# The input stage's order of work, and the products' low parts on GpSimd

## The diff under test

Opening: the loads of units 1, 2 and 3 go to other places between the x tiles; ScalarE runs a Copy before the first tile is there; the order of high parts, squares, low parts and sums changes; TensorE takes unit 1's tiles between those of unit 0, and runs the statistics and their spread one unit later. Input stage: the decay rate is computed before the norm's statistics; the layer norm's statistics of v come before the LRU's products; the low parts of v's first two tiles and of all eight products go from VectorE to GpSimd, between its weight splits; the recurrences move one place ahead. The number of passes over data stays the same.

```diff
--- before.py
+++ after.py
@@ -32,7 +32,6 @@
 RAW = 6
 RING = 3
 UNIT = KT * P
-LAG = 5
 FIRST = UNIT // 2
 
 WARM_UP = 14
@@ -223,8 +222,8 @@
             sem(n) for n in ("gates_mm", "gate_sig", "ix_done", "tanh_done", "expm_done", "expm_root"))
         tr_mm, ln_var_done, ln_root, ln_norm, ln_affine, v_hi, v_lo = (
             sem(n) for n in ("tr_mm", "ln_var_done", "ln_root", "ln_norm", "ln_affine", "v_hi", "v_lo"))
-        sgu_masked, sgu_mm, sgu_free, gelu_u, gelu_g, y_prod, y_hi, y_lo = (
-            sem(n) for n in ("sgu_masked", "sgu_mm", "sgu_free", "gelu_u", "gelu_g", "y_prod", "y_hi", "y_lo"))
+        v_lo_dve, sgu_masked, sgu_mm, sgu_free, gelu_u, gelu_g, y_prod, y_hi, y_lo = (
+            sem(n) for n in ("v_lo_dve", "sgu_masked", "sgu_mm", "sgu_free", "gelu_u", "gelu_g", "y_prod", "y_hi", "y_lo"))
         up_free, conv_done, silu_done, prod_done, act_hi, act_lo = (
             [sem(f"{n}{layer}") for layer in range(2)]
             for n in ("up_free", "conv_done", "silu_done", "prod_done", "act_hi", "act_lo"))
@@ -287,11 +286,14 @@
             sp.dma_start(x[:, 0], x_in[:, 0]).then_inc(x_in_sem[0], 16)
             sp.dma_start(raw[:, 0, FIRST:], weights[0, :, FIRST:]).then_inc(raw_in[0], 16)
             for m in range(1, KT):
+                if m == 2:
+                    load_unit(1)
+                elif m == KT - 1:
+                    load_unit(2)
                 sp.dma_start(x[:, m], x_in[:, m]).then_inc(x_in_sem[m], 16)
-                if m in (5, 7):
-                    load_unit(m // 2 - 1)
+            load_unit(3)
             sp.dma_start(par[:, C_FFN:], params[:, C_FFN:]).then_inc(par_in, 16)
-            for c in range(3, RAW):
+            for c in range(4, RAW):
                 load_unit(c)
             sp.dma_start(relt[:], rel_rev).then_inc(rel_in, 16)
 
@@ -358,12 +360,26 @@
                                     ).then_inc(first_lo, 1)
             pool.wait_ge(w_hi, 1)
             nc.gpsimd.tensor_tensor(w0l[:, FIRST:], raw[:, 0, FIRST:], w0h[:, FIRST:], ALU.subtract).then_inc(w_lo, 1)
-            split_lo(1)
+            w1h, w1l = (w[:, 1].rearrange("p k c -> p (k c)") for w in (wh, wl))
+            pool.wait_ge(w_hi, 2)
+            nc.gpsimd.tensor_tensor(w1l[:, 0:FIRST], raw[:, 1, 0:FIRST], w1h[:, 0:FIRST], ALU.subtract
+                                    ).then_inc(first_lo, 1)
+            nc.gpsimd.tensor_tensor(w1l[:, FIRST:], raw[:, 1, FIRST:], w1h[:, FIRST:], ALU.subtract).then_inc(w_lo, 1)
             split_lo(2)
             nc.gpsimd.memset(maskt[:], MASKED).then_inc(maskt_done, 1)
             for c in range(3, U_AG0):
                 split_lo(c)
 
+            def v_split_lo(n):
+                pool.wait_ge(v_hi, n + 1)
+                nc.gpsimd.tensor_tensor(mxl[:, n], vg[:, n], mxh[:, n], ALU.subtract).then_inc(v_lo, 1)
+
+            def y_split_lo(s):
+                y = Y_ORDER[s]
+                pool.wait_ge(y_hi, s + 1)
+                nc.gpsimd.tensor_tensor(yl[:, y], (rec if y < MT_A else vg)[:, y % MT_A], yh[:, y],
+                                        ALU.subtract).then_inc(y_lo, 1)
+
             pool.wait_ge(raw_in[U_SGU % RAW], 16 * (U_SGU // RAW + 1))
             pool.wait_ge(w_lo, U_AG0)
             nc.gpsimd.memset(raw[CHUNK:P, U_SGU % RAW].rearrange("p (g i) -> p g i", g=GROUPS)[:, :, 0:CHUNK],
@@ -371,9 +387,24 @@
 
             pool.wait_ge(sgu_masked, 1)
             split_lo(U_AG0)
-            for c in range(U_SGU, 3 * RAW):
+            v_split_lo(0)
+            v_split_lo(1)
+            split_lo(U_SGU)
+            split_lo(U_AG1)
+            split_lo(U_AG1 + 1)
+            y_split_lo(0)
+            y_split_lo(1)
+            split_lo(U_AG1 + 2)
+            y_split_lo(2)
+            y_split_lo(3)
+            assert U_OUT == 3 * RAW
+            y_split_lo(4)
+            for m in range(1, MT_A):
+                split_lo(U_OUT + m - 1)
+                y_split_lo(4 + m)
+            for c in range(U_OUT + MT_A - 1, 4 * RAW):
                 split_lo(c)
-            with pool.Fori(0, UNITS // RAW - 3) as turn:
+            with pool.Fori(1, UNITS // RAW - 3) as turn:
                 for c in range(3 * RAW, 4 * RAW):
                     split_lo(c, turn)
 
@@ -433,23 +464,35 @@
 
             w0h = wh[:, 0].rearrange("p k c -> p (k c)")
             act.wait_ge(const_done, 3)
+            preload(ACT.Copy)
             act.wait_ge(first_in, 16)
             nc.scalar.activation(w0h[:, 0:FIRST], raw[:, 0, 0:FIRST], ACT.Copy).then_inc(first_hi, 1)
             act.wait_ge(gains_in, 16)
 
-            for m in range(KT + LAG):
-                if m < KT:
-                    act.wait_ge(x_in_sem[m], 16)
-                    norm_hi(0, m)
-                if m == 0:
-                    act.wait_ge(raw_in[0], 16)
-                    nc.scalar.activation(w0h[:, FIRST:], raw[:, 0, FIRST:], ACT.Copy).then_inc(w_hi, 1)
-                if m in (5, 7):
-                    split_hi(m // 2 - 1)
-                if m >= LAG:
-                    if m >= LAG + 2:
-                        square_free(0, m - LAG)
-                    norm_square(0, m - LAG, (m - LAG) % 2)
+            def first_tile(m):
+                act.wait_ge(x_in_sem[m], 16)
+                norm_hi(0, m)
+
+            def first_square(m):
+                if m >= 2:
+                    square_free(0, m)
+                norm_square(0, m, m % 2)
+
+            first_tile(0)
+            act.wait_ge(raw_in[0], 16)
+            nc.scalar.activation(w0h[:, FIRST:], raw[:, 0, FIRST:], ACT.Copy).then_inc(w_hi, 1)
+            first_tile(1)
+            split_hi(1)
+            first_tile(2)
+            first_tile(3)
+            for m in range(4, KT - 1):
+                first_square(m - 4)
+                first_tile(m)
+            first_square(3)
+            split_hi(2)
+            first_tile(KT - 1)
+            for m in range(4, KT):
+                first_square(m)
             act.wait_ge(lam_abs, 1)
             nc.scalar.activation(ln_tmp, ln_var, ACT.Exp, scale=-1.0).then_inc(lam_exp, 1)
             split_hi(U_AX + 3)
@@ -480,11 +523,11 @@
                 act.wait_ge(ix_done, m + 1)
                 nc.scalar.activation(expm[:, m], rec[:, m], ACT.Tanh, scale=lru_rate[:, m:m + 1]).then_inc(tanh_done, 1)
             split_hi(U_BU + 3)
+            act.wait_ge(ln_var_done, 1)
+            nc.scalar.activation(ln_rstd, ln_var, ACT.Sqrt).then_inc(ln_root, 1)
             for m in range(MT_A):
                 act.wait_ge(expm_done, m + 1)
                 nc.scalar.activation(expm[:, m], expm[:, m], ACT.Sqrt, scale=-1.0).then_inc(expm_root, 1)
-            act.wait_ge(ln_var_done, 1)
-            nc.scalar.activation(ln_rstd, ln_var, ACT.Sqrt).then_inc(ln_root, 1)
             split_hi(U_BU + 4)
             for n in range(4):
                 act.wait_ge(ln_affine, n + 1)
@@ -509,9 +552,11 @@
                 nc.scalar.activation(yh[:, Y_ORDER[s]], src[:, Y_ORDER[s] % MT_A], ACT.Copy).then_inc(y_hi, 1)
 
             split_hi(U_AG0 + 3)
-            for s in range(4):
-                split_y(s)
+            split_y(0)
+            split_y(1)
             split_hi(U_SGU + 3)
+            split_y(2)
+            split_y(3)
             gelu_gate(0)
             split_y(4)
             for m in range(1, MT_A):
@@ -726,16 +771,17 @@
             link(nc.vector.memset(acc[:], 0.0))
             link(nc.vector.memset(axp[:, 0:A_CONV - 1], 0.0))
 
-            for m in range(KT + LAG):
-                if m < KT:
-                    norm_lo(0, m)
-                if m >= LAG:
-                    norm_add(0, m - LAG, (m - LAG) % 2)
+            for m in range(4):
+                norm_lo(0, m)
+            for m in range(4, KT):
+                norm_add(0, m - 4, m % 2)
+                norm_lo(0, m)
+            for m in range(4, KT):
+                norm_add(0, m, m % 2)
             lam = par[:, C_LRU:C_LRU + 8 * MT_A].rearrange("p (m k) -> p m k", k=8)[:, :, 7]
             dve.wait_ge(par_in, 16)
             link(ts(lru_rate, lam, -1.0, None, ALU.mult))
             tt(ln_var, lam, lru_rate, ALU.max).then_inc(lam_abs, 1)
-            statistics(0)
 
             def decay_rate():
 
@@ -752,6 +798,9 @@
                 link(stt(lru_rate, ln_rstd, 2.0, lru_rate, ALU.mult, ALU.add))
                 ts(lru_rate, lru_rate, -8.0, None, ALU.mult).then_inc(rate_done, 1)
 
+            decay_rate()
+            statistics(0)
+
             def scaled_out(unit, dst):
 
                 index = unit if unit < U_GATES else unit - 1 if unit <= U_AG0 else unit - 2
@@ -782,22 +831,20 @@
             conv_lo(MT_A - 1)
             for m in range(MT_A):
                 scaled_out(U_BV + m, vg[:, m])
-            decay_rate()
             for m in range(MT_A):
 
                 dve.wait_ge(gate_sig, 2 * m + 2)
                 tt(axc[:, m], axc[:, m], expm[:, m], ALU.mult).then_inc(ix_done, 1)
-            for m in range(MT_A):
-
```

(67 more changed lines are left out.)

## The program it belongs to

```python
def rms_norm(x, g):
    y = xf * lax.rsqrt(jnp.mean(xf * xf, axis=-1, keepdims=True) + EPS)
    return (y * g.astype(jnp.float32)).astype(x.dtype)
...
def rglru_sgu_mixer(h, w_in, conv_w, conv_b, w_r, b_r, w_i, b_i, lam, ln_g, ln_b, w_s, b_s, w_out):
    z = h @ w_in
    a_x, a_g, b_u, b_v = jnp.split(z, 4, axis=-1)
    a_x = causal_dwconv(a_x, conv_w, conv_b)
    y_a = rg_lru(a_x, w_r, b_r, w_i, b_i, lam) * jax.nn.gelu(a_g)
    y_b = spatial_gating(jax.nn.gelu(b_u), jax.nn.gelu(b_v), ln_g, ln_b, w_s, b_s)
    return jnp.concatenate([y_a, y_b], axis=-1) @ w_out
...
# rg_lru: log_a = -LRU_C * r * softplus(-lam); a = exp(log_a)
#         u = sqrt(-expm1(2 * log_a)) * (i * x); h = scan of h = a * h + u
# spatial_gating: v = layer_norm(v); mixed = masked w_s @ v + b_s (blocks of 128); u * mixed
...
x = x + rglru_sgu_mixer(rms_norm(x, norm_ab[e]), ...)
x = x + conv_ffn(rms_norm(x, norm_ffn[layer]), ...)
# layer 1: x + chunk_band_attention(rms_norm(x), ...), x + conv_ffn(...); at the end rms_norm(x)
```

## The kernel as it stood

| | |
|---|---|
| median of 3 runs | 1150.55 us (1150.32 to 1150.84) |
| time of the profiled execution | 1149.86 us |
| its span in the profile | 1148.0 us |
| mean granted TensorE clock | 0.986 |
| busy: PE, DVE, ACT, POOL | 97%, 60%, 37%, 45% |
| idle of PE in the first 210 us waiting for x's low parts (L695) | 6.7 us, 4 waits |
| idle of PE there waiting for the products' low parts (L842) | 6.2 us, 2 waits |

### One profiled run, no edit

How to read it: one execution, slowest core, us unless ns; L and a number is a source line. 1 busy time by engine, 2 the same in 40 slices (tenths; PEclk the granted TensorE clock), 3 DMA queues, 4 the chain that set the end, 5 groups by cost and what they waited for, 6 DMA issues and landing times.

```text
span 1148.0 us, 15559 instructions
## 1 busy us (share of the span) xinstructions
PE 1116.6 (97%) x5215; PEld 921.9 (80%) x5215; DVE 687.7 (60%) x1091; ACT 430.2 (37%) x658; POOL 521.3 (45%) x401
## 2 busy tenths in 40 slices
PE   7999799999999999999999999999999999999996
PEld 5887588888888888778788888888888888887785
DVE  5879865766666652222667776675766666641113
ACT  5284343332223232323556565544232232232321
POOL 4444563544444445554333323274444444445552
PEclk8998899999999999999999999999999999999998
DMA  8282222332233223323233222132332232232302
GB/s 274 84 257 74 74 92 76 109 109 92 91 97 104 91 92 110 110 94 107 92 101 102 75 90 90 39 110 85 104 105 91 91 104 97 91 106 96 110 19 74
DMA packets 37589, 115.08 MB, mean 100 GB/s; under 512 B 4753, under 2 KB 7441, under 8 KB 37553
## 3 DMA queue, kind: packets, MB, share of 16 engines
q1 hardware_dynamic: 35376, 110.41, 29.2%
q10 hardware_dynamic: 2176, 4.19, 1.2%
HBM read 112.19 MB, written 6.59 MB: 103 GB/s over the span
## 4 chain that ended last, share of the span: by engine, by line
PE 34%; issue 33%; POOL 22%; DVE 1%; POOLq 0%; ACT 0%; DVEq 0%
POOL wl L346 12%; PE bank L1078 11%; PE bank L1079 11%; PE bank L1080 11%; POOL wl L345 10%; DVE x L1071 0%; PE bank L1264 0%; POOLq L343 0%; PE bank L1263 0%; PE bank L1311 0%; POOLq L376 0%; ACT wh L399 0%; PE bank L1303 0%; PE bank L1304 0%; PE bank L1125 0%
## 5 line engine op out<-in xcount | busy, mean ns | idle before, releaser
L345 POOL TENSOR_TENSOR wl<-raw,wh 128x512 fp32r<-128x512 f32 x191 | 253.8, 1329 | 600.3 <-ACT wh L399 600.3
L1078 PE MATMUL bank<-xh,wh 128*128 128x512 f32 x1008 | 397.0, 394 | 6.8 <-DVE xl L695 6.7
L1080 PE MATMUL bank<-xh,wl 128*128 128x512 f32 x1008 | 393.3, 390 | 0.0
L1079 PE MATMUL bank<-xl,wh 128*128 128x512 f32 x1008 | 393.2, 390 | 0.0
L399 ACT ACTIVATE wh<-raw 128x1024 fp32r<-128x1024 f32 x191 | 202.2, 1059 | 364.3 <-PE bank L1080 318.8
L346 POOL TENSOR_TENSOR wl<-raw,wh 128x512 fp32r<-128x512 f32 x191 | 265.5, 1390 | 0.0
L1078 PEld LDWEIGHTS bank<-xh,wh 128*128 128x128 f32 x1008 | 190.0, 188 | 49.4 <-DVE xl L695 7.9
L1080 PEld LDWEIGHTS bank<-xh,wl 128*128 128x128 f32 x1008 | 189.7, 188 | 40.2
L1079 PEld LDWEIGHTS bank<-xl,wh 128*128 128x128 f32 x1008 | 190.1, 189 | 37.9
L1078 PE MATMUL bank<-ah,wh 128*128 128x512 f32 (+1 forms) x357 | 136.2, 381 | 0.0
L1079 PE MATMUL bank<-al,wh 128*128 128x512 f32 (+1 forms) x357 | 134.4, 376 | 0.0
(11 more groups left out here) (195 smaller groups left out, 1114.9 us busy)
## 6 DMA issues: line engine op xcount, KB each, us to landing
raw<-weights SPq DMA_DIRECT2D x191, 512.0 KB, 3.3
bias_scratch<-ext_scratch SPq DMA_DIRECT2D x1, 4096.0 KB, 18.8
bias<-bias_scratch ACTq DMA_DIRECT2D x8, 512.0 KB, 3.6
x<-x_in SPq DMA_DIRECT2D x8, 256.0 KB, 5.9
out<-x SPq DMA_DIRECT2D x4, 384.0 KB, 3.0
raw<-weights SPq DMA_DIRECT2D x2, 256.0 KB, 3.4
out<-x SPq DMA_DIRECT2D x2, 256.0 KB, 2.2
lng<-ln_g SPq DMA_DIRECT2D x1, 256.0 KB, 9.6
```

Of the source, the lines that this page charges most:

```text
L345: nc.gpsimd.tensor_tensor(low[:, 0:FIRST], raw[:, c % RAW, 0:FIRST], high[:, 0:FIRST], ALU.subtract)
L1078: nc.tensor.matmul(dst, w_hi_part, m_hi, start=first, stop=False)
L1079: nc.tensor.matmul(dst, w_hi_part, m_lo, start=False, stop=False)
L1080: return nc.tensor.matmul(dst, w_lo_part, m_hi, start=False, stop=last)
```

## Measured

Run time stayed within half a per cent, down by 0.43%.

| | before | after |
|---|---|---|
| median, us | 1150.55 (1150.32 to 1151.36, 5 runs) | 1145.47 (1144.75 to 1147.43, 5 runs) |
| ratio to before | | 0.9957 (0.9944 to 0.9969) |
| the profiled execution: time, span, clock | 1149.86, 1148.0, 0.986 | 1147.43, 1145.5, 0.988 |
| busy POOL | 521.3 us | 535.7 us |

The kernel became 5.1 us faster, where 12.5 us were forecast. The profiled execution of the changed kernel is the slowest of its five, with a mean clock of 0.988 against 0.990 to 0.991 in the others; so its timeline shows less of the gain than the median (1148.0 and 1145.5 us of span, 2.5 us apart).

The account below looks back on a forecast made before the run. TensorE was taken to set the time; regaining 4.0 us in the opening, 4.5 before the gating and 4.0 at the output projection, 12.5 us in sum, gave 1138.0 us, between 1132.5 and 1144.5, with chance 0.94 of faster.

Parts of the forecast that it names:

- The opening: New opening fills TensorE's waits on late x tiles with unit 1's matmuls: 4.0 of 7.7 us regained.
- Ahead of the gating: Before the spatial gating, v's statistics run during VectorE's tanh wait and v's low parts are halved: 4.5 of 4.9 us.
- The output projection: Products' low parts leave VectorE's serial chain, with GpSimd becoming the next limit: 4.0 of 6.2 us regained.
- The warning about GpSimd: GpSimd holds weight low parts behind products and stretches VectorE's passes; TensorE waits three times about 5 us: 1153 us; slower 0.03.
- the third term: At the output projection, moving the products' low parts off VectorE's chain was to regain 4.0 of 6.2 us.

## Review

### Why the forecast of 12.5 us was wrong: one of its three terms held

The kernel became faster, by 5.1 us (ratio 0.9957, 0.9944 to 0.9969), where 12.5 us and at the least 6.1 us had been forecast. The forecast took TensorE as what sets the time and added what it would stop losing at three places: 4.0 us in the opening, 4.5 us ahead of the spatial gating, 4.0 us at the output projection.

**The main cause of the measured gain is the input stage.** With it alone, and the opening of before, the kernel took 1144.91 us (ratio 0.9948, 0.9935 to 0.9962), the whole gain. Within it the largest part is the earlier statistics of v together with v's low parts: putting these two back raised the changed kernel from 1145.47 to 1149.13 us, 3.7 us. What the input stage shortens is VectorE's chain. In the profile of the input stage alone the gating's first sum starts at 101.11 us in place of 103.16; from there to the end of TensorE's last wait at the output projection it is 33.2 us in place of 34.5; and behind that wait TensorE restarts at full clock (six matmuls in 1.51 us), where before it had run 2.7 us at half (six in 2.73 us), about 1.2 us lost. These are some 4.6 of the 4.7 us between the two spans (1148.0 and 1143.3 us).

**The opening: forecast 4.0 us, measured none.** With the opening alone the kernel took 1151.05 us, a ratio of 1.0002 (0.9993 to 1.0012). The waits did shrink (x's low parts from 6.7 to 4.0 us) and TensorE had units 0 and 1 done about 3.0 us earlier (25.4 in place of 28.4 us). What I left out: the same diff puts the norm's statistics behind five tiles of unit 2 and their spread behind three tiles of unit 3. So the statistics ran at 28.79 us where they had run at 28.41, and rstd was written at 34.90 us in place of 32.48 (in five profiles with this opening it came at 32.44 to 34.90 us, so at best no later than before, though units 0 and 1 were always done 3.0 us earlier or more). VectorE cannot empty a bank before rstd, and ScalarE makes unit 4's high part only behind rstd; TensorE, early, waited 1.52 us for unit 4 and 2.7 us in sum, and VectorE's chain began 2.4 us late. With the opening alone some of this was made good on the way: the gating's first sum was 0.6 us late, and so was the end of TensorE's last wait. With the statistics right behind units 0 and 1, their spread one unit earlier and the decay rate moved behind v's scaled outputs, rstd came at 29.77 us, those waits vanished, and the time fell by another 2.3 us to 1143.12 us; what each of these moves gave is not told apart. Not all passes of the opening were slower beside GpSimd's, as the prediction has it: ScalarE's high parts of x kept their length (0.70 us at 12.26 us beside one, 0.71 us at 15.37 us, where GpSimd idled), while VectorE's low parts took 0.74 us alone (14.72 us) and 1.77 us beside one (18.51 us). The step that failed is that tiles gained on TensorE in the opening were taken as gained at the end; I did not follow the one value, rstd, that everything behind it waits for.

**Ahead of the gating: forecast 4.5 us, measured 3.7 us** (the two moves put back, as above). The mechanism held: VectorE's statistics of v fill time in which it had waited 2.91 us for the tanh, TensorE is busy for all of 96 to 105 us at a granted clock of 1.00, and no wait of over 0.51 us is left there. In the traces the moves take 2.2 us out of VectorE's way from rstd to the gating's first sum (66.8 us with them, 69.0 us without). The size was somewhat too large.

**The output projection: forecast 4.0 us, measured about 1.** This is the second step that failed: I had taken the products' low parts (4.69 us for the first four, then 1.6 us each) as removed from VectorE's chain. They were long because of GpSimd's passes beside them (two in those 4.69 us; 2.50 us for the same four with GpSimd idle), and moving them to GpSimd made the others long. The recurrence's product went from 0.69 to 1.81 us and the scan from 1.23 to 2.17 us, and a round of VectorE takes 6.4 us with the low part on GpSimd against 6.0 us with it on VectorE. The pairs of passes take turns in these traces: one issued while the other engine's runs ends its own length, less 0.1 to 0.2 us, behind the other's end (VectorE's product of 0.69 us 0.54 us behind, its scan of 1.23 us 1.09 us, GpSimd's pass of 1.28 us 1.06 us). So a low part moved from VectorE to GpSimd takes 0.69 us out of what takes turns and puts 1.28 us into it. Two runs show what that costs. With the four low parts of the recurrence on GpSimd cut to 64 of 512 columns the round fell to 4.5 us and the time to 1141.15 us. With all eight low parts back on VectorE the time was 1143.91 us, not slower than the changed kernel (ratios 0.9946 and 0.9957, their intervals overlap). From the first gating sum of VectorE to the end of TensorE's last wait there it is 131.65 - 99.31 = 32.3 us with the eight on VectorE, 134.90 - 101.72 = 33.2 us with them on GpSimd, and 137.63 - 103.16 = 34.5 us in the kernel before. So 1.3 us were gained there (34.5 to 33.2), the size of this term in the traces. VectorE has the same passes in that stretch in the first and the last of these, three recurrences and seven low parts among them, and idles in neither; the 2.1 us between the two are stretching. The first four low parts took 2.50 us in place of 4.69 and the seventh 0.69 in place of 1.57, while one more product of the gating took 1.62 us in place of 0.69. They changed because the lists put GpSimd's weight passes elsewhere: ScalarE makes one unit's high part two products earlier, and the recurrences stand one place ahead. Which of the two moves gave how much was not run by itself. So the move to GpSimd cost about 0.8 us there, and the new order of the lists paid for it.

Not every pass of VectorE was stretched beside one of GpSimd: its scaled banks, which read one of their two inputs from a bank, stayed at 0.69 us, as the one at 123.30 us in the run with the four low parts cut, beside a GpSimd pass from 122.68 to 124.40 us. And of the scan and GpSimd's pass it was the later one that grew: where the scan had started first (120.44 against 120.48 us) it took 1.23 us and GpSimd's pass 2.24 us, and where GpSimd's had (122.01 against 122.64 us), the scan took 2.17 us.

**The warning about GpSimd was half right.** Named as the strongest way to the other side were weight units held behind products in GpSimd's list, passes of VectorE stretched by GpSimd's, and three waits of about 5 us for TensorE, 1153 us in all. The stretching came and took much of the third term. The three waits did not come. In the changed kernel TensorE waited 4.47 us for the output projection's first unit, whose low part was done at 125.87 us. GpSimd's list had little part in it: it began that low part at 122.01 us, 0.4 us after the high part was there (121.65 us), and the high part stands in ScalarE's list behind the fifth product's, in the kernel before as well. The low part's two passes took 3.9 us beside VectorE's, 3.8 us before. So TensorE could start this unit only 0.8 us earlier than before (125.96 and 126.79 us), while it had reached it 4.4 us earlier.

**What stays open.** A mere 0.51 us of wait is left at the gating and 6.5 us at the output projection; with the gating's two moves put back it is 2.7 us and again 6.5 us, with the last wait ending 1.6 us later. How the two moves share the 3.7 us no run here tells. Nor does one tell how much of it is the granted clock: in executions with a mean clock of 0.990 or 0.991 the kernel with the moves put back took 1147.73 to 1149.13 us and the changed kernel 1144.75 to 1145.82 us, some 3 us apart, of which the traces show 2.2 us.

### What to carry to other kernels

Before a faster opening is counted, follow the one value that all later engines wait for (here rstd): with its place in the lists moved back the gain was gone, and the same edit with that value kept early was worth 2.3 us more. Here a pass over two SBUF tensors on VectorE was not taken off the chain by giving it to GpSimd, which had passes of its own there: where a trace shows the passes of the two taking turns, add up both engines' unstretched lengths, and move a pass only if that sum falls (0.69 us out, 1.28 us in, here some 0.8 us lost in the traces). Waits of the bounding engine at successive stages were not a sum to be regained (12.5 us added, 5.1 us measured); look for the chain that ends the last of them.

### What the runs showed of the hardware that I had not expected

Passes of VectorE and GpSimd over two SBUF tensors took turns in these traces, whichever engine's came first. GpSimd's weight pass of 128x512 took 1.28 us alone (at 72.38 us in the kernel before, VectorE idle), 2.24 us when it was issued 0.04 us behind a scan of 1.23 us, and 2.18 us when the scan had 1.1 us left; VectorE's product of the recurrence took 0.69 us alone (at 121.98 us in the kernel before, GpSimd idle) and 1.81 us when issued 0.01 us behind a GpSimd pass of 1.28 us. In these rows the time in which a pass was held up stands in its length (1.12 of the 1.81 us), not as idle time ahead of it.

The granted clock after an idle stretch differed between executions of nearly the same work. After 4.47 us of idling TensorE restarted at 0.50 in the changed kernel and stayed there for 5.3 us, a matmul every 0.43 us; after 4.57 us in the kernel with the low parts back on VectorE its first matmul still had the full clock (0.47 us, not 0.77), and then it ran at half for 3.3 us, from 123.95 to 127.25 us. At the next wait, after 2.02 us of idling, the changed kernel ran at half again for 3.2 us, and the other, after 2.05 us, at full clock throughout:

```profile
123.65 0.47 PE L1112 MATMUL bank<-yh,wh 128*128 128x512 f32 x1 [4.57 <-issue]
...
131.65 0.50 PE L1112 MATMUL bank<-yh,wh 128*128 128x512 f32 x1 [2.05 <-DVE yl L874]
```

In the opening such a difference came with a later rstd: in the five profiles with the same opening TensorE's matmuls went at half pace for 3.1 to 3.2 us in three, where rstd came at 32.44 to 34.27 us, and for 6.2 us in two, where it came at 34.74 and 34.90 us.
